# V of three pairs while x arrives, row sums beside weighted V, row 1 in two pieces

## The chip, the cores and the metric

The kernel runs on all 8 cores of one Trainium2 chip, one launch, with no traffic between the cores. Each core works out 128 of the 1024 tokens (and 16 tokens of halo ahead of them), so it computes keys and values of all tokens, queries of its own. The metric is the device time of the slowest core, the median of several runs. TensorE is PE, VectorE DVE, ScalarE ACT, GpSimd POOL, and SyncE (SP) issues nearly all DMAs.

## The reference

Two decoder layers in float32, D = 1024, 1024 tokens, 16 heads of 64. The first has forgetting attention, the second a causal pooling mixer, each followed by a squared-ReLU MLP. What this change touches is the start of the attention:

```python
h = rmsnorm(x, l0_norm_mix)
q, k, v = jnp.split(h @ w_qkv, 3, axis=-1)
log_f = jax.nn.log_sigmoid(h @ w_f + b_f)
cum = jnp.cumsum(log_f, axis=1)
logits = q @ k.T * scale + (cum[query] - cum[key])      # per head, causal
o = softmax(logits) @ v
x = x + o @ w_o
```

## The kernel before

Each engine has its program written out by hand, and semaphores order them. On TensorE the order is: V of the heads of two pairs and the gate columns, while x arrives; keys and queries of head pair 0; then a loop over eight head pairs; then the output product, MLP 0, the pooling layer, MLP 1.

**Exact products.** Products of x with V, K and Q weights are made of three float32r matmuls: high part times high part, low times high, high times low. ScalarE makes the high part (`vg_hi`, `w_hi`, `xg` for x times gain) and VectorE the low part by a subtraction. The contraction is over 8 rows of x (`KD` = 8, 128 channels each, "row k" below), so a group of output columns costs 8 x 3 matmuls.

**While x arrives.** `X_PIECES` lists the DMAs of x: row 0 in three pieces (tokens 512 to 767, 768 to 1023, 0 to 511), then seven whole rows, with the V and gate weights of a row (`w_vg`, 272 columns: 256 of V, 16 of gates) issued behind x of the same row by SP, those of row 0 by ScalarE's queue. For each row and each of eight token tiles there are 3 matmuls with x as the stationary and 272 weight columns as the moving operand, into one bank per tile. ScalarE does for each row: x times gain, high weights, squares of x. VectorE: low part of x, low weights, sum of squares. TensorE starts with `IDLE_FIRST` = 2 idle matmuls (each two passes) and has `IDLE_ROW` = 2 more ahead of the last tile of row 0. In row 7, behind the first tile, eight one-column matmuls sum the squares over the partitions (`stat_full`, L1238).

**Pair loop.** In iteration p TensorE does: `scores(p)` in two halves with half of `keys(p + 1, 0)` behind each, `sums(p - 1)`, `queries(p + 1)`, `keys(p + 1, 1)`, `weighted_values(p - 1)`. Behind pairs 2 and 4 comes a block of V for two more pairs (`values`, 8 tiles x 8 rows x 3 matmuls of 256 columns), and V of the last two pairs is worked in at pair 7. ScalarE moves the scores out (`logits`), takes exponentials (`probs`), splits weights; VectorE takes maxima, subtracts them (`shifted`), adds up the exponentials of eight key tiles (`sums`), inverts the row sums (`inverse_sums`) and scales the output (`attn_out`). The `sums` of TensorE are four passes with a stationary operand of ones, 64 columns wide, which finish the row sums; weighted V has the same shape, keys and queries are 128 wide. All sums but the last write to bank 6, beside the weighted V.

**Weights.** `unit_order` lists all weight units of 512 KB in order of use. SP issues them in that order, each after a wait for its slot: ring A (4 slots of 8 KB per partition) up to the end of V, ring B (16 slots) behind it. `split_until(n)` splits all units up to n.

Of the kernel before, what the change touches and what calls it, by code (L numbers as in the profile page):

```python
# [62 lines left out]
RING_A, RING_B = 4, 16  # L63
# [25 lines left out]
IDLE_FIRST, IDLE_ROW, IDLE_POOL = 2, 2, 1  # L89
# [39 lines left out]
def build(nc, weights, w_vg, x_t, x_own, b_f, gains, pool_scale, key_cols, mask, tri_in, ident_in, band_in, band_halo_in,  # L129
          gain_out, out):  # L130
    ctx = ExitStack()
    with ctx:
# [37 lines left out]
        v_sb = at("values", [P, NT * VQ], F32, VK)  # L170
# [10 lines left out]
        max_tmp = [at(f"max_tmp{i}", [P, NT * Q2 // 2], F32, LP + 18432 + 9216 * i) for i in range(2)]  # L181
# [5 lines left out]
        sum_tmp = at("sum_tmp", [P, NT * Q2 // 2], F32, SC)  # L187
# [36 lines left out]
        ring_a = [ring_slot(f"a{i}", RA + 8 * KB * i) for i in range(RING_A)]  # L224

        a_places = [RA + 8 * KB * ((FIRST_B + i + RING_A - 1) % RING_A) for i in range(RING_A)]
# [4 lines left out]
        slot_q0 = ring_slot("q0", LP + 18432)  # L231

        def slot_of(u):

            if u == 1:
                return slot_q0
            return ring_a[(u + RING_A - 1) % RING_A] if u < FIRST_B else ring_b[(u - FIRST_B) % RING_B]
# [11 lines left out]
        vg_hi_done, vg_lo_done = sem("w_vg_hi"), sem("w_vg_lo")  # L249
        w_in_a = [sem(f"w_in_a{i}") for i in range(RING_A)]  # L250
# [38 lines left out]
        for p in range(PAIRS - 1):  # L289
            proj += [("k", p + 1, 0), ("q", p + 1), ("k", p + 1, 1)]  # L290
            if p in (2, 4):
                proj += [("v", p // 2, t) for t in range(NT)]
        proj += [("v", 3, t) for t in range(NT)]
# [6 lines left out]
        V_PAIR = {1: 2, 2: 4, 3: PAIRS - 1}  # L300
# [13 lines left out]
        PV_BANKS, SUM_BANKS = [6] * (PAIRS - 1) + [4], [6] * (PAIRS - 1) + [5]  # L314
# [5 lines left out]
        def sum_psum(p):  # L320
            return bank(SUM_BANKS[p])[:, QN:Q2]
# [72 lines left out]
        def _(sp):  # L394
            def load_unit(u):

                if u < FIRST_B:
                    if u >= RING_A:
                        sp.wait_ge(*used(u - RING_A))
                    elif u == 1:  # L400

                        sp.wait_ge(sq_done, KD - 1)
                        sp.wait_ge(xg_lo, FIRST_PIECES + KD - 2)
# [3 lines left out]
                    s = w_in_a[(u + RING_A - 1) % RING_A]  # L407
                else:
                    b = u - FIRST_B
                    if b < 2:  # L410
                        sp.wait_ge(*used(u - RING_A))
# [93 lines left out]
        def _(act):  # L505
# [46 lines left out]
            for n, (k, c0, c1) in enumerate(X_PIECES):  # L552
# [6 lines left out]
                if n < FIRST_PIECES - 1:  # L559
                    continue  # L560
# [1001 lines left out]
```

## Time and profile before

| | |
|---|---|
| median of 3 runs | 511.44 us (511.38 to 511.73) |
| the profiled execution | 512.72 us |
| its span, core 1 (slowest) | 510.9 us |
| spans of all cores | 508.5 to 510.9 us |
| PE busy | 499.7 us, 98% |
| PEld / DVE / ACT busy | 449.3 / 247.6 / 246.7 us |
| DMA | 92.10 MB, mean 180 GB/s |

The profile is of one execution, with times in microseconds from the first instruction of the core. A TensorE row of the order of time gives the start, the duration of one or more merged matmuls, the line, and how many; matmuls overlap, so what one costs is read from start to start. "Granted clock" is the share of TensorE's full clock. On core 1, V and gates of the first two pairs run from 5.55 to 37.40 us, the pair loop starts at 51.72 us, and the output product starts at 256.09 us.

### The profile page before, as it was taken

To read this page: it belongs to the slowest core of one execution; us is meant where nothing else is said; L and a number is where in the kernel's file an instruction comes from. 1 tells how busy PE (TensorE), PEld (TensorE's weight loads), DVE (VectorE), ACT (ScalarE), POOL (GpSimd) and SP (SyncE) were. 2 spreads that over 40 slices of the span, in tenths; PEclk is the share of its full clock that TensorE was granted. 3 is DMA by queue.
4 is the path that set the end of the run, shared out by engine and by line. 5 is a ranking of instruction groups with operands and counts; after the bars stand their busy time and mean duration, and the time that the engine had idled before them with its cause. 6 is when DMAs were issued, how large, how long until landed. Compare 5 with 4: busy or idle time off the path is not lost.

```text
span 510.9 us, 8378 instructions; the slowest of 8 cores (508.5 to 510.9 us)
## 1 busy us (share of the span) xinstructions
PE 499.7 (98%) x3540; PEld 449.3 (88%) x3540; DVE 247.6 (48%) x350; ACT 246.7 (48%) x432; POOL 19.3 (4%) x30
## 2 busy tenths in 40 slices
PE   7999999999999999999999999999999999999994
PEld 4998878899888998789999999999999888888883
DVE  2964468531368115575211212110125777898873
ACT  5946874622755236755112000100015689998751
POOL 0000000000000000000000300000000000000000
PEclk9989999999999999999999999999999999999998
DMA  7912412110222012131199999989997499999941
GB/s 191 314 53 83 147 65 83 42 42 0 84 83 81 4 49 75 43 124 42 12 301 329 338 333 317 336 264 301 274 274 220 115 329 336 320 335 337 321 171 41
DMA packets 27428, 92.10 MB, mean 180 GB/s; under 512 B 3584, under 2 KB 5120, under 8 KB 27392
## 3 DMA queue, kind: packets, MB, share of 16 engines
q1 hardware_dynamic: 27104, 91.42, 55.8%
q8 instruction: 28, 0.46, 0.4%
q10 hardware_dynamic: 288, 0.16, 0.1%
q14 instruction: 8, 0.07, 0.0%
HBM read 91.04 MB, written 0.52 MB: 179 GB/s over the span
## 4 chain that ended last, share of the span: by engine, by line
PE 91%; DVE 3%; DMA 2%; ACT 2%; issue 1%; SPq 1%; ACTq 0%
PE acc L1373 12%; PE acc L1309 12%; PE acc L1113 6%; PE acc L1114 6%; PE acc L1115 6%; PE acc L1093 5%; PE acc L1094 5%; PE acc L1095 5%; PE acc L1170 3%; PE acc L1192 3%; PE acc L1284 3%; PE acc L1404 3%; PE acc L1439 3%; PE acc L1437 3%; PE acc L1438 3%; PE acc L1406 3%
## 5 line engine op out<-in xcount | busy, mean ns | idle before, releaser
L767 DVE TENSOR_TENSOR w_lob<-w_rawb,w_hib 128x1024 fp32r<-128x1024 f32 x66 | 76.8, 1220 | 6.3 <-ACT w_hib L516 5.9
L516 ACT ACTIVATE w_hib<-w_rawb 128x1024 fp32r<-128x1024 f32 x66 | 65.1, 1048 | 3.8 <-DMA w_rawb<-in_weights 3.6
L1309 PE MATMUL acc<-mlp_in,w_rawb 128*128 128x144 f32 x512 | 63.0, 286 | 0.0
L1373 PE MATMUL acc<-hidden,w_rawb 128*128 128x144 f32 x512 | 63.0, 286 | 0.0
L1373 PEld LDWEIGHTS acc<-hidden,w_rawb 128*128 128x128 f32 x512 | 62.8, 190 | 0.0
L1309 PEld LDWEIGHTS acc<-mlp_in,w_rawb 128*128 128x128 f32 x512 | 62.9, 190 | 0.0
L589 ACT ACTIVATE logit<-acc,neg_decay_cols,key_scale 128x144 f32<-128x144 f32 x128 | 48.2, 486 | 17.3 <-PE acc L1170 17.2
L1093 PE MATMUL acc<-w_hia,x_gain_parts 128*128 128x256 f32 x192 | 54.8, 286 | 0.0
L1094 PE MATMUL acc<-w_hia,x_gain_parts 128*128 128x256 f32 x192 | 54.3, 283 | 0.0
L1095 PE MATMUL acc<-w_loa,x_gain_parts 128*128 128x256 f32 x192 | 54.3, 283 | 0.0
L1113 PE MATMUL acc<-x_gain_parts,w_hia 128*128 128x512 f32 x128 | 51.6, 403 | 0.0
L1114 PE MATMUL acc<-x_gain_parts,w_hia 128*128 128x512 f32 x128 | 50.1, 391 | 0.0
L1115 PE MATMUL acc<-x_gain_parts,w_loa 128*128 128x512 f32 x128 | 49.9, 389 | 0.0
L530 ACT ACTIVATE values<-acc,rstd_col 128x256 f32<-128x256 f32 x32 | 14.6, 476 | 53.0 <-PE acc L1095 50.4
L767 DVE TENSOR_TENSOR w_loa<-w_rawa,w_hia 128x1024 fp32r<-128x1024 f32 x21 | 25.0, 1220 | 30.8 <-ACT w_hia L516 30.8
L1093 PEld LDWEIGHTS acc<-w_hia,x_gain_parts 128*128 128x128 f32 x192 | 36.8, 192 | 0.9 <-issue 0.6
L1095 PEld LDWEIGHTS acc<-w_loa,x_gain_parts 128*128 128x128 f32 x192 | 36.8, 192 | 0.0
L1094 PEld LDWEIGHTS acc<-w_hia,x_gain_parts 128*128 128x128 f32 x192 | 36.8, 192 | 0.0
L956 DVE TENSOR_TENSOR hidden<-act_sb 128x288 f32<-128x288 f32 x16 | 9.2, 572 | 53.1 <-ACT act_sb L668 53.1
L876 DVE TENSOR_TENSOR logit<-logit,mask 128x32 f32<-128x32 f32 (+1 forms) x16 | 4.5, 323 | 59.3 <-ACT logit L589 59.3
L668 ACT ACTIVATE act_sb<-acc 128x288 f32<-128x288 f32 x16 | 6.6, 411 | 54.5 <-PE acc L1309 54.5
L1113 PEld LDWEIGHTS acc<-x_gain_parts,w_hia 128*128 128x128 f32 x128 | 24.0, 188 | 6.4
(184 smaller groups left out, 878.5 us busy)
## 6 DMA issues: line engine op xcount, KB each, us to landing
w_rawb<-in_weights SPq DMA_DIRECT2D x138, 512.0 KB, 9.1
w_rawa<-in_weights SPq DMA_DIRECT2D x21, 512.0 KB, 3.5
x_stage<-in_x_t SPq DMA_DIRECT2D x7, 512.0 KB, 11.2
w_vg_raw<-in_w_vg SPq DMA_DIRECT2D x7, 136.0 KB, 10.6
residual<-in_x_own SPq DMA_DIRECT2D x1, 576.0 KB, 6.3
w_rawq<-in_weights SPq DMA_DIRECT2D x1, 512.0 KB, 3.8
gain_row<-in_gain_out SPq DMA_DIRECT2D x1, 512.0 KB, 10.0
out<-y_nat SPq DMA_DIRECT2D x2, 256.0 KB, 2.3
```

Source lines behind the costliest of these rows:

```text
L516: act.activation(hi[:, :], raw[:, :], ACT.Copy).then_inc(w_hi, 1)
L589: act.activation(logit[p % 2][:, t * Q2 + half * QN:t * Q2 + (half + 1) * QN], score_psum(t, half), ACT.Identity, bias=ncol[:, t * HEADS + ...
L767: dve.tensor_tensor(lo[:, :], raw[:, :], hi[:, :].bitcast(F32), ALU.subtract).then_inc(w_lo, 1)
L1093: pe.matmul(dst, xg_hi_t(k, t * P, P), hi[:, c], start=(k == 0), stop=False)
L1094: pe.matmul(dst, xg_lo_t(k, t * P, P), hi[:, c], start=False, stop=False)
L1095: mm = pe.matmul(dst, xg_hi_t(k, t * P, P), lo[:, c], start=False, stop=(k == KD - 1))
L1113: pe.matmul(bank(proj_bank(n)), hi[:, w], xg_hi_t(k, c * HALF, HALF), start=(k == 0), stop=False)
L1114: pe.matmul(bank(proj_bank(n)), hi[:, w], xg_lo_t(k, c * HALF, HALF), start=False, stop=False)
L1115: mm = pe.matmul(bank(proj_bank(n)), lo[:, w], xg_hi_t(k, c * HALF, HALF), start=False, stop=(k == KD - 1))
L1170: mm = pe.matmul(score_psum(t, half), k_sb[r, t * P:(t + 1) * P], q_sb[p % 2][r, :], start=True, stop=True)
L1309: mm = pe.matmul(bank(2 * (i % 3) + half, QN), slot_of(u)[0][:, k * P:(k + 1) * P], h_t[:, k * QN:(k + 1) * QN], start=(k == 0), stop=(k = ...
L1373: mm = pe.matmul(bank(DN0_BANKS[j % 2], QN), slot_of(u)[0][:, kk * P:(kk + 1) * P], hid[:, k * QN:(k + 1) * QN], start=(k == 0), stop=(k = ...
```

## The change

- V comes in widths of 384, 384 and 256 columns (pairs 0 to 2, 3 to 5, 6 and 7) instead of four times 256. The start computes 384 columns of V and 16 of gates (`VG` = 400). One block behind pair 2 computes 384 columns, from three units of 128 columns each, whose slots lie side by side; the block behind pair 4 is gone. The last 256 columns are computed at pair 7 as before.
- The weights of a row are issued, and split by ScalarE and VectorE, ahead of the row's x. Those of row 0 are issued by SP behind the first piece of x. Row 1 of x comes in two pieces. Squares of row k - 1 are made behind x of row k. The idle matmuls within row 0 are gone, three instead of two stand ahead of it.
- TensorE's `sums(p - 1)` stand ahead of `weighted_values(p - 1)`, behind `queries` and `keys`, and write to bank 5 behind the columns of the queries; queries and V tiles in that bank wait for the inverse sums. On VectorE the inverse sums of p - 1 follow the sums of p; there are two `sum_tmp` buffers.
- Ring A has five slots; the first two units have slots and semaphores of their own.

```diff
-VQ = 256
-VG = VQ + HEADS
+V_WIDTHS = (384, 384, 256)
+V_FIRST = (0, 3, 6)
+V_BEHIND = 2
+VG = V_WIDTHS[0] + HEADS
-X_PIECES = [(0, HALF, HALF + 2 * P), (0, HALF + 2 * P, T), (0, 0, HALF)] + [(k, 0, T) for k in range(1, KD)]
-FIRST_PIECES = len(X_PIECES) - KD + 1
+X_PIECES = [(0, HALF, HALF + 2 * P), (0, HALF + 2 * P, T), (0, 0, HALF), (1, HALF, T), (1, 0, HALF)]
+X_PIECES += [(k, 0, T) for k in range(2, KD)]
+FIRST_PIECES = 3
-RING_A, RING_B = 4, 16
+RING_A, RING_B = 5, 16
-IDLE_FIRST, IDLE_ROW, IDLE_POOL = 2, 2, 1
+IDLE_FIRST, IDLE_POOL = 3, 1
...
-        if p in (2, 4):
-            order += [("v", p // 2, 0), ("v", p // 2, 1)]
-    order += [("v", 3, 0), ("v", 3, 1)]
+        if p == V_BEHIND:
+            order += [("v", 1, i) for i in range(3)]
+    order += [("v", 2, 0), ("v", 2, 1)]
...
-        PV_BANKS, SUM_BANKS = [6] * (PAIRS - 1) + [4], [6] * (PAIRS - 1) + [5]
+        PV_BANKS = [6] * (PAIRS - 1) + [4]
+        SUM_BANKS = [proj_bank(PROJ["q", p + 2]) for p in range(PAIRS - 2)] + [6, 5]
...
         # SP
-                    if u >= RING_A:
+                    if u >= RING_A + 2:
                         sp.wait_ge(*used(u - RING_A))
...
                     elif b == 2:
 
-                        sp.wait_ge(row_done, 1)
+                        sp.wait_ge(pv_full, V_FIRST[2])
...
             for n, (k, c0, c1) in enumerate(X_PIECES):
+                c = slice(k * VG, (k + 1) * VG)
+                if k and X_PIECES[n - 1][0] < k:
+                    sp.dma_start(vg_raw[:, c], w_vg[k]).then_inc(vg_in[k], 16)
                 sp.dma_start(x_stage[k][:, c0:c1], x_t[k][:, c0:c1]).then_inc(x_in[n], 16)
-                if k:
-                    c = slice(k * VG, (k + 1) * VG)
+                if n == 0:
                     sp.dma_start(vg_raw[:, c], w_vg[k]).then_inc(vg_in[k], 16)
...
         # ScalarE
             for n, (k, c0, c1) in enumerate(X_PIECES):
+                if k and X_PIECES[n - 1][0] < k:
+                    weights_hi(k)
                 act.wait_ge(x_in[n], 16)
                 act.activation(xg[:, k * T + c0:k * T + c1], x_stage[k][:, c0:c1], ACT.Copy, scale=gain_sb[:, k:k + 1]).then_inc(xg_hi, 1)
...
+                if n == 0:
+                    weights_hi(0)
+                if k and (k == KD - 1 or X_PIECES[n + 1][0] > k):
+                    squares(k - 1)
+            squares(KD - 1)
...
-                    split_until(U["k", p + 1] + 3)
+                    split_until(U["k", p + 1] + (4 if p == V_BEHIND else 3))
...
         # VectorE, pairs 2 to 6
-                    inverse_sums(p - 1)
                     q_scaled(p + 1)
                     shifted(p, 0)
                     shifted(p, 1)
-                    split_until(U["k", p + 1] + 3)
+                    split_until(U["k", p + 1] + (4 if p == V_BEHIND else 3))
                     sums(p)
+                    inverse_sums(p - 1)
                     attn_out(p - 1)
...
         # TensorE
+                if proj[n][0] == "q" and proj[n][1] > 2:
+                    pe.wait_ge(inv_done, proj[n][1] - 2)
+                elif proj[n][0] == "v" and proj_bank(n) in SUM_BANKS[:PAIRS - 2]:
+                    pe.wait_ge(inv_done, min(V_PAIR[proj[n][1]], PAIRS - 2))
...
+                if q == 1:
+
+                    dst = dst.rearrange("p (s n) -> p s n", s=3)
+                    slots = parts_a[:, 0:3 * 2048].rearrange("p (s n) -> p s n", s=3)
+                    lo, hi = slots[:, :, k * P:(k + 1) * P], slots[:, :, 1024 + k * P:1024 + (k + 1) * P]
+                    if t == 0 and k == 0:
+                        pe.wait_ge(w_lo, U["v", 1, 2] + 1)
...
                 pe.wait_ge(sum_step, 3 * p + 3)
-                if SUM_BANKS[p] in PV_BANKS[:p]:
+                if p < PAIRS - 2:
+                    pe.wait_ge(q_step, 2 * (p + 2) + 1)
+                if p == PAIRS - 2:
                     pe.wait_ge(o_done, p)
...
-                if n == FIRST_PIECES - 1:
-                    first_row(range(c0 // P, c1 // P - 1))
-                    idle(3, IDLE_ROW, idle_in)
-                    first_row([c1 // P - 1])
-                else:
-                    first_row(range(c0 // P, c1 // P))
-            for k in range(1, KD):
+                first_row(range(c0 // P, c1 // P))
+            for n, (k, c0, c1) in enumerate(X_PIECES[FIRST_PIECES:], FIRST_PIECES):
                 pe.wait_ge(vg_lo_done, k + 1)
                 c = slice(k * VG, (k + 1) * VG)
-                pe.wait_ge(xg_lo, FIRST_PIECES + k)
-                for t in V0_ORDER:
+                pe.wait_ge(xg_lo, n + 1)
+                for t in (t for t in V0_ORDER if c0 <= t * P < c1):
...
             for p in range(PAIRS):
                 scores(p)
                 if p < PAIRS - 1:
-                    if p:
-                        sums(p - 1)
                     queries(p + 1)
                     keys(p + 1, 1)
                     if p:
+                        sums(p - 1)
                         weighted_values(p - 1)
-                    if p in (2, 4):
+                    if p == V_BEHIND:
                         for t in range(NT):
-                            values(p // 2, t)
+                            values(1, t)
```

## Rows read from the trace of the kernel before

**Rows 1.** The page, busy time of each engine, share of the span and instructions.

```profile
PE 499.7 (98%) x3540; PEld 449.3 (88%) x3540; DVE 247.6 (48%) x350; ACT 246.7 (48%) x432; POOL 19.3 (4%) x30
```

**Rows 2.** The view of the cores: span and mean granted clock.

```profile
core 0: 510.7 us, clock 0.996
core 1: 510.9 us, clock 0.994
```

**Rows 3.** Stretches, core 1: us, PE, PEld, DVE, ACT, POOL busy, clock, DMA share, GB/s.

```profile
105.36:128.58 23.22, 23.22 (x194) 23.09 (x193) 4.15 (x6) 5.22 (x9) 0.00 (x0) 1.00 0.03 11
```

**Rows 4.** Order of time, core 1, TensorE, 512 columns; 18 matmuls from first to last.

```profile
419.82 0.39 PE L1405 MATMUL acc<-w_hib,mlp_in_parts 128*128 128x512 f32 x1
...
423.90 0.39 PE L1405 MATMUL acc<-w_hib,mlp_in_parts 128*128 128x512 f32 x1
```

**Rows 5.** Order of time, core 0, TensorE: row 1, stat matmuls, first key matmul.

```profile
12.04 0.39 PE L1229 MATMUL acc<-w_vg_hi,x_gain_parts 128*128 128x272 f32 x1
...
30.60 1.88 PE L1238 MATMUL acc<-ones,x_squares_sum 128*128 128x1 f32 x16
...
35.03 0.39 PE L1113 MATMUL acc<-x_gain_parts,w_hia 128*128 128x512 f32 x1
```

**Rows 6.** Order of time, core 1, TensorE: idle matmuls, third piece of row 0.

```profile
1.55 3.75 PE L1199 MATMUL acc<-idle_operand,ones 128*128 128x512 f32 x4 [1.55 <-POOL idle_operand L464]
...
8.38 0.61 PE L1210 MATMUL acc<-w_vg_hi,x_gain_parts 128*128 128x272 f32 x3 [0.86 <-ACT x_gain_parts L554]
```

**Rows 7.** Order of time, core 1: ScalarE at x rows 1 and 2, then VectorE's three steps.

```profile
9.38 1.15 ACT L554 ACTIVATE x_gain_parts<-x_stage,gains 128x1024 fp32r<-128x1024 f32 x1 [0.20 <-DMA x_stage<-in_x_t]
...
12.67 1.15 ACT L554 ACTIVATE x_gain_parts<-x_stage,gains 128x1024 fp32r<-128x1024 f32 x1 [0.62 <-DMA x_stage<-in_x_t]
...
16.54 1.28 DVE L801 SCALAR_TENSOR_TENSOR x_gain_parts<-x_stage,gains,x_gain_parts 128x1024 fp32r<-128x1024 f32 x1
17.74 0.44 DVE L806 TENSOR_TENSOR w_vg_lo<-w_vg_raw,w_vg_hi 128x272 fp32r<-128x272 f32 x1
18.09 1.22 DVE L797 TENSOR_TENSOR x_squares_sum<-x_squares_sum,x_squares 128x1024 f32<-128x1024 f32 x1
```

**Rows 8.** Core 1: the stretch behind the stat matmuls, and its first key matmul.

```profile
34.00:36.00 2.00, 2.00 (x11) 2.00 (x10) 0.90 (x5) 0.14 (x1) 0.00 (x0) 0.50 0.00 0
...
37.40 0.40 PE L1113 MATMUL acc<-x_gain_parts,w_hia 128*128 128x512 f32 x1
```

**Rows 9.** Order of time, core 1, TensorE, pair 2: keys, sums, queries.

```profile
94.92 0.39 PE L1115 MATMUL acc<-x_gain_parts,w_loa 128*128 128x512 f32 x1
...
95.24 0.47 PE L1149 MATMUL acc<-sum_tmp,ones 128*64 128x144 f32 x4
...
95.64 0.40 PE L1132 MATMUL acc<-x_gain_parts,w_hia 128*128 128x288 f32 x1
...
96.06 0.34 PE L1132 MATMUL acc<-x_gain_parts,w_hia 128*128 128x288 f32 x1
```

**Rows 10.** The same at pair 0, and the wide query matmul three pairs later.

```profile
59.70 0.39 PE L1115 MATMUL acc<-x_gain_parts,w_loa 128*128 128x512 f32 x1
...
60.24 0.34 PE L1132 MATMUL acc<-x_gain_parts,w_hia 128*128 128x288 f32 x1
...
60.98 0.34 PE L1132 MATMUL acc<-x_gain_parts,w_hia 128*128 128x288 f32 x1
```

**Rows 11.** Order of time, core 1, TensorE: sums of pair 7 between weighted V.

```profile
253.78 0.41 PE L1149 MATMUL acc<-sum_tmp,ones 128*64 128x144 f32 x4
254.03 2.13 PE L1192 MATMUL acc<-logit,values 128*64 128x144 f32 x32
```

**Rows 12.** Order of time, core 1, VectorE, pair 2.

```profile
99.05 0.25 DVE L786 TENSOR_TENSOR queries<-acc,q_half 128x144 f32<-128x144 f32 x1
...
102.10 2.35 DVE L767 TENSOR_TENSOR w_loa<-w_rawa,w_hia 128x1024 fp32r<-128x1024 f32 x2
104.37 1.35 DVE L902 TENSOR_TENSOR sum_tmp<-logit 128x1152 f32<-128x1152 f32 x1
```

More of the change, by code:

```diff
@@ L180, in build @@
         logit = [at(f"logit{i}", [P, NT * Q2], F32, LP + 9216 * i) for i in range(2)]
-        max_tmp = [at(f"max_tmp{i}", [P, NT * Q2 // 2], F32, LP + 18432 + 9216 * i) for i in range(2)]
+        max_tmp = [at(f"max_tmp{i}", [P, NT * Q2 // 2], F32, LP + 18432 + 4608 * i) for i in range(2)]
         OT = 180 * KB
@@ L249, in build @@
         vg_hi_done, vg_lo_done = sem("w_vg_hi"), sem("w_vg_lo")
+        w_in_first = [sem(f"w_in_first{i}") for i in range(2)]
         w_in_a = [sem(f"w_in_a{i}") for i in range(RING_A)]
@@ L918, in _ @@
             sums(1)
+            inverse_sums(0)
             attn_out(0)
@@ L1084, in value_step @@
                 n = PROJ["v", q, t]
[L1085 to L1088 removed]
+                dst = bank(proj_bank(n), V_WIDTHS[q])
                 if k == 0:
                     bank_free(n)
[L1091 to L1095 removed]
+                if q == 1:
[4 more added lines that the diff above has]
+                        pe.wait_ge(w_lo, U["v", 1, 2] + 1)
+                else:
+                    u = U["v", 2, k // 4]
+                    c = slice(k % 4 * V_WIDTHS[2], (k % 4 + 1) * V_WIDTHS[2])
+                    lo, hi = (w[:, c] for w in slot_of(u)[1:])
+                    if t == 0 and k % 4 == 0:
+                        pe.wait_ge(w_lo, u + 1)
+                pe.matmul(dst, xg_hi_t(k, t * P, P), hi, start=(k == 0), stop=False)
+                pe.matmul(dst, xg_lo_t(k, t * P, P), hi, start=False, stop=False)
+                mm = pe.matmul(dst, xg_hi_t(k, t * P, P), lo, start=False, stop=(k == KD - 1))
                 if k == KD - 1:
@@ L1184, in weighted_values @@
                 out_v = bank(PV_BANKS[p], QN)
+                g = max(i for i, first in enumerate(V_FIRST) if first <= p)
                 for t in range(NT):
-                    pe.wait_ge(v_done, NT * (p // 2) + t + 1 if p > 1 else NT)
+                    pe.wait_ge(v_done, NT * g + t + 1 if g else NT)
                     if t % 4 == 0:
@@ L1236, in _ @@
                             pe.wait_ge(sq_added, KD - 1)
-                            for n in range(NT):
-                                mm = pe.matmul(bank(V0_ORDER[0])[:, SS + n:SS + n + 1], sq_sum[:, n * P:(n + 1) * P], ones[:, 0:1],
+                            for tile in range(NT):
+                                mm = pe.matmul(bank(V0_ORDER[0])[:, SS + tile:SS + tile + 1], sq_sum[:, tile * P:(tile + 1) * P], ones[:, 0:1],
                                                start=True, stop=True)
@@ L1512, in weight_units @@
     cut = {
-        "v": lambda q, half: tiles(w_qkv[half * HALF:(half + 1) * HALF], 2 * D + q * VQ, VQ),
+        "v": lambda g, i: (tiles(w_qkv, 2 * D + V_FIRST[1] * P + i * P, P) if g == 1 else
+                           tiles(w_qkv[i * HALF:(i + 1) * HALF], 2 * D + V_FIRST[2] * P, V_WIDTHS[2])),
         "k": lambda p: tiles(w_qkv, D + p * P, P),
```

135 lines of the change are left out of this document (68 added, 67 removed).

## The prediction

> **What bounds the kernel.** I read the page first, then the waits of TensorE, then its order of time around each edit. The page shows TensorE busy for 499.7 of 510.9 us, with VectorE and ScalarE at half that [rows 1]. In such a profile a shorter wait elsewhere buys nothing: what counts is TensorE's own work, its restarts and its few gaps. The span is that of core 1; core 0 ends only 0.2 us before it [rows 2]. The slowest core sets the time, so every sum below is made for core 0 too. The execution took 512.7 us, 1.8 us around its span, and lies 1.3 us over the median of 511.4; I take the change in span as the change in the median.
>
> **What a matmul costs by its width.** Each later V block has 192 matmuls of 256 columns and takes 23.22 us up to the first score matmul, so 0.1204 us a matmul, after 0.1 us for the turn to the scores [rows 3]; there are two such blocks ahead of the last pair. A 512-column matmul takes 4.08 us / 18 = 0.2267 us [rows 4]. The line through both has a slope of 0.415 ns a column and about 13.4 ns that come with each matmul, whatever its width. It gives 0.1736 us for 384 columns and 0.180 us for 400. In the start, core 0 takes from 12.04 to 30.60 us for 147 matmuls of 272 columns, 0.1263 us each, where the line has 0.127 [rows 5].
>
> **V in three widths.** Columns stay the same: 272 + 3 x 256 = 1040 before, 400 + 384 + 256 = 1040 after. Each width has 8 tiles x 8 rows x 3 products = 192 matmuls, so there are 192 fewer, and the pure saving in work is 192 x 13.4 ns = 2.6 us. Where it lands: the V blocks behind pairs 2 and 4 (2 x 23.2 us) become one of 23.2 + 192 x 0.0532 = 33.45 us. That is -12.95 us in the pair loop, with the turn of one block. The last block keeps its 256 columns.
>
> The Trainium skill's page "TensorE: Matmul & The Clock Gate" (section "Wait — 56ns, not 53.3ns?") gives a full-clock start-to-start of N / 2.4 GHz plus about 2.5 ns. By it 192 fewer matmuls would save an estimated 0.5 us instead of 2.6. The 512-column rows stand against it, with 226.7 ns where it has some 216.
>
> **The start.** Before, core 1 runs the first row in pieces, with a pause before the third (8.38 us), and puts a filler of idle matmuls ahead of the last tile; on core 0 row 1 begins at 12.04 us and keys(0, 0) at 35.03 us [rows 5, 6]. From the stat matmuls at 30.60 to the keys there are 21 matmuls (2.65 us) and 1.78 us for the stat.
>
> After, I follow row 0 piece by piece. The idle matmuls ahead of it grow from 4 passes, 3.75 us at the slow start [rows 6], to 6, so they end some 0.9 to 1.7 us later, near 6.5 us. Tiles 4 to 7 then need 12 x 0.18 = 2.2 us, to 8.7 us. The third piece is there at about 8.6 us (8.38 and 0.2 for 64 KB more of weights ahead of it). All four of its tiles take 2.2 us, so row 0 ends at 10.8 to 11.2 us. Row 1's first half has weights of 200 KB each for rows 0 and 1, and 768 KB of x, ahead of or in it: 1168 KB. Row 1 of before had 512 + 136 + 512 = 1160 KB, and its scaling on ScalarE began at 9.38 us [rows 7]. So the half lands at the same moment, but costs half a row on ScalarE and VectorE, about 0.72 and 0.75 us, with its weights already split: ready at 10.9 us. I take 11.2 us for row 1, where before had 12.04. From there 168 matmuls x 0.180 = 30.2 us and 1.8 us of stat: keys begin at 43.2 us. On core 0 that is **+8.2 us**.
>
> What must hold for this: the other engines keep up. VectorE needs 1.28 + 0.44 + 1.22 us a row [rows 7], after some 3.1 with 400 columns of weights, and ScalarE less; TensorE's row grows to 24 x 0.180 = 4.3 us. Before, 3.0 us stood against 3.0, now there is slack. SP issues each weight DMA one place earlier, 64 KB larger, and w_vg[0] moves from ScalarE's queue to the second place of SP's; the DMA then has 712 KB a row, at some 300 KB/us 2.4 us, again under 4.3. Only row 2 is near: on core 1 its x was there at 12.67 us [rows 7]; 328 KB more ahead of and with it add 1.1 us, scaling 2.5 us, so 16.3 us against a need at 11.2 + 4.3 = 15.5 us. Up to 1 us may be lost there on cores whose x comes late; core 0 had its row 1 0.2 us earlier already, and I charge it nothing. The squares, a row later, end near 32 us, and the stat matmuls need them only at 38 us; before, TensorE waited about 0.3 us for them on core 1.
>
> **Clock.** On core 1 the granted clock is at 0.50 (1.2 of 2.4 GHz) in 34 to 36 us, after the stat matmuls, whose one column leaves TensorE nearly idle [rows 8]; its keys start at 37.40 us [rows 8], 2.4 us after core 0's. These 2 us at half clock alone cost 1 us, with their edges some 1.5. The same stat stands in the new kernel, so a core can be hit again for as much; I count none, as core 0 ends as late without it, and a hit on core 0 would give 506.5, inside the range.
>
> **Sums beside weighted V.** At p = 2 the last 512-column key matmul starts at 94.92, the sums at 95.24, the queries at 95.64, their second wide matmul at 96.06: 1.14 us [rows 9]. At p = 0, where no sums stand between, the same ends lie at 59.70 and 60.24 us: 0.54 us [rows 10]. So sums there cost 0.60 us, most of it two changes of the matmul's shape. Between two weighted V, which have the shape of the sums, they cost 0.25 us (253.78 to 254.03) [rows 11]. Six pairs (sums of 0 to 5) save 0.35 us each: **-2.1 us**. The sums now wait for the first step of q_scaled of the pair two on, which begins at 99.05 us [rows 12], while TensorE comes to them near 103 us; with weighted V alone queued behind them nothing is lost. The inverse sums go behind VectorE's sums, 1 us later; their readers (attn_out, the queries two pairs on, the second V tile in bank 5) come at least 0.5 us later than that.
>
> **One new wait.** V of pairs 3 to 5 needs all three split units at its first matmul. VectorE ends its subtractions of max_all at 102.1 us and splits two units to 104.37 us [rows 12]; a third makes it 105.45 us. TensorE comes there at 105.36 - 0.35 = 105.0 us. That is **+0.45 us** (none if VectorE is quicker, 1 us if the third split also holds up the query halves). Ring A with five slots and the units' new waits release loads earlier, and o2's slot is loaded at pair 6 instead of early; the output product begins only 30 us after that. These cost nothing as long as the weights land within those margins, and 1.6 us a unit if not.
>
> **The sum** for core 0: +8.2 - 12.95 - 2.1 + 0.45 = -6.4 us. For core 1, with keys at 37.40 us before because of the clock, and up to 1 us late in row 2, it is about -7.5 us, so core 0 sets the end. 511.4 - 6.4 = **505.0 us**.
>
> **Rivals.**
> - *x feeds the longer rows late.* Not only row 2 but the first halves wait for DMA, as w_vg[0] is now behind x in one queue and all cores read at once. TensorE then loses 1 to 3 us in the start, with 2 us 507.0. For it speaks that before had its only data waits just there; against it that every row now gives the DMA 1.3 us more.
> - *The fixed part is not per matmul.* If the 13.4 ns went with columns, equal columns would give equal time and the 2.6 us are lost: 507.6. The page quoted above pulls that way. The rows at 256, 272 and 512 columns lie on one line with an intercept, which speaks against it.
> - *The sums save nothing*, since the shape change only moves: 507.1. Against it, at 253.78 there is no gap.
> - *Strided operands, slower.* V of three pairs reads its moving operand in three pieces from three ring slots. The only strided moving operand of before is the wide query matmul: a pair of it (288 columns) and a 144-column one takes 0.74 / 3 = 0.247 us [rows 10], where the line has 0.134 + 0.073 = 0.207. If these 0.040 us are the price of the stride, 192 of them cost 7.7 us: 512.7 us, slower. It decides from 6.4 / 192 = 0.033 us each. Against it: the stat matmuls of one column take 1.88 / 16 = 0.12 us each [rows 5], so a narrow matmul cannot be left sooner than about 0.11 us, and 0.134 + 0.11 = 0.244 explains the pair without any stride.
> - *Better than the sum*: x early, no wait for the third split, core 0's losses in the tail gone: 503.2.
>
> **Numbers.** Forecast 0.58 (its own range 503.8 to 506.3), x late 0.14, fixed part 0.06, sums 0.06, better 0.09, strided 0.05, a mix near no change 0.02. The 80% range goes from 503.2 to 507.6. A change under 0.2% (1 us) can't be told from none here: faster 0.92, same 0.03, slower 0.05.
>
> **What would show it.** The 400-column matmuls at 0.180 us and the 384-column ones at 0.174 us start to start; keys(0, 0) near 43 us on all cores; one V block of 33 us and none behind pair 4; from the last key matmul to the second wide query matmul 0.54 us in all pairs; a wait of about half a microsecond for w_lo ahead of V. I am wrong if TensorE waits for x_gain_parts beyond row 2, or if the 384-column matmuls take over 0.2 us.

## The result, and the profile after

The changed kernel takes 505.86 us (median, 505.85 to 506.41) where the one before takes 511.41 us beside it: a ratio of 0.989, 95% interval 0.9875 to 0.991, so some 5.5 us less. Forecast were 505.0 us and 503.2 to 507.6. Cores that ran at a lower clock, and the times of executions that had such cores, are left out here and below (with the one of the changed kernel, 556.9 us, its median is 506.13 us), which leaves w1_behind, row1_whole and w0_act below without a time; what is left is called undisturbed. The profiled execution took 506.41 us.

The page, busy time of each engine, against [rows 1]:

```profile
PE 491.5 (97%) x3346; PEld 445.7 (88%) x3346; DVE 250.4 (50%) x350; ACT 243.1 (48%) x424; POOL 19.3 (4%) x30
```

TensorE is 8.2 us less busy, and of its records 194 are gone (192 V matmuls and two idle passes). The cores, against [rows 2]:

```profile
core 0: 503.0 us, clock 0.995
...
core 6: 504.6 us, clock 0.995
```

The slowest core is now core 6, and the page, like all that follows where no core is named, is of core 6. The spans of the eight cores run from 503.0 to 504.6 us. What TensorE waited for (us in total, times, longest):

```profile
PE acc L1268 <- DVE x_gain_parts L832: 2.3, 1, 2.3
PE acc L1243 <- POOL idle_operand L478: 1.5, 1, 1.5
PE acc L1213 <- ACT logit L613: 0.8, 2, 0.6
PE acc L1134 <- DVE w_parts_a L791: 0.5, 1, 0.5
```

Two of these core 1 of before did not have: 2.3 us at the first matmul of row 1, and 0.5 us ahead of the V block. Here is TensorE's order of time, which answers to [rows 5, 6 and 8]:

```profile
9.85 0.89 PE L1260 MATMUL acc<-w_vg_lo,x_gain_parts 128*128 128x400 f32 x4
13.06 0.42 PE L1268 MATMUL acc<-w_vg_hi,x_gain_parts 128*128 128x400 f32 x1 [2.32 <-DVE x_gain_parts L832]
...
39.87 1.84 PE L1277 MATMUL acc<-ones,x_squares_sum 128*128 128x1 f32 x16
41.57 0.43 PE L1268 MATMUL acc<-w_vg_hi,x_gain_parts 128*128 128x400 f32 x1
...
45.51 0.39 PE L1154 MATMUL acc<-x_gain_parts,w_hik 128*128 128x512 f32 x1
```

and the same first matmul of row 1 on core 0:

```profile
10.99 0.42 PE L1268 MATMUL acc<-w_vg_hi,x_gain_parts 128*128 128x400 f32 x1
```

Read three stretches from it. Row 1 starts at 13.06 us on core 6, at 10.99 us on core 0, and at 11.87 us in the mean of eight cores. From there to the keys it is 32.45 us on core 6, and within 0.02 us of that on six others (32.73 on core 0). From the keys to the first matmul of the output product it is 204.2 us on every core. So what differs between cores is almost only the start of row 1. Worked out the same way from both traces:

| us | before, core 1 | after, core 6 | before, mean of 8 | after, mean of 8 |
|---|---|---|---|---|
| keys(0, 0) start | 37.40 | 45.51 | 35.49 | 44.35 |
| keys to output product | 218.69 | 204.24 | 218.69 | 204.22 |
| output product to end | 254.8 | 254.8 | 255.5 | 255.0 |
| span | 510.9 | 504.6 | 509.7 | 503.6 |

The pair loop gains 14.5 us and the start gives 8.1 to 8.9 back. The V block, as a stretch (us, PE, PEld, DVE, ACT, POOL busy, clock, DMA share, GB/s), against [rows 3]:

```profile
113.38:146.86 33.48, 33.48 (x192) 33.23 (x192) 5.97 (x7) 5.97 (x9) 0.00 (x0) 1.00 0.00 0
```

One block of 33.48 us stands for two of 23.22: 12.96 us less. Around pair 2, TensorE's order of time, against [rows 9 and 11]:

```profile
102.68 0.39 PE L1156 MATMUL acc<-x_gain_parts,w_loa 128*128 128x512 f32 x1
...
103.22 0.34 PE L1173 MATMUL acc<-x_gain_parts,w_parts_a 128*128 128x288 f32 x1
...
110.41 0.47 PE L1192 MATMUL acc<-sum_tmp,ones 128*64 128x144 f32 x4
110.71 2.13 PE L1236 MATMUL acc<-logit,values 128*64 128x144 f32 x32
113.38 0.41 PE L1134 MATMUL acc<-w_parts_a,x_gain_parts 128*128 128x384 f32 x1 [0.54 <-DVE w_parts_a L791]
```

From the last key matmul to the second wide query matmul it is 0.54 us where it was 1.14, and the sums cost 0.30 us (110.41 to 110.71) ahead of weighted V. Behind it is the new wait for the third split unit.

Why row 1 is late on core 6 stands in the order of ScalarE there:

```profile
9.62 0.54 ACT L571 ACTIVATE w_vg_hi<-w_vg_raw 128x400 fp32r<-128x400 f32 x1 [1.45 <-DMA w_vg_raw<-in_w_vg]
11.41 1.37 ACT L583 ACTIVATE x_gain_parts<-x_stage,gains 128x512 fp32r<-128x512 f32 x2 [1.24 <-DMA x_stage<-in_x_t]
```

and the second of these rows on core 0:

```profile
9.34 1.43 ACT L583 ACTIVATE x_gain_parts<-x_stage,gains 128x512 fp32r<-128x512 f32 x2 [0.68 <-DMA x_stage<-in_x_t]
```

All three wait for DMA. On both cores the two halves of row 1 are scaled one directly behind the other (x2); what differs is that on core 6 the first half is there 2.1 us later. VectorE follows (12.16 us), TensorE at 13.06. In the mean of eight cores ScalarE starts on row 1 at 10.22 us, where before it did at 9.19 us. What the DMAs moved on core 6 in that time:

```profile
4.00:6.00 2.00, 2.00 (x6) 1.04 (x5) 1.01 (x3) 1.38 (x3) 0.00 (x0) 1.00 1.05 165
6.00:8.00 2.00, 1.97 (x11) 1.64 (x10) 0.38 (x1) 0.55 (x1) 0.00 (x0) 1.00 0.79 154
8.00:10.00 2.00, 1.68 (x9) 1.64 (x10) 0.75 (x1) 0.55 (x2) 0.00 (x0) 1.00 0.91 295
10.00:12.00 2.00, 0.74 (x5) 0.41 (x3) 0.57 (x1) 0.76 (x2) 0.00 (x0) 1.00 1.03 336
```

The engines are 79 to 105% busy at 154 and 165 GB/s, and then move 295 and 336. In the mean of eight cores they move 155 GB/s in 4 to 6 us and 157 in 6 to 8 us, where the kernel before had 160 and 229.

### The profile page after: what moved, and what is told of

It reads as the page before. It is cut to its first block, busy times and chain, and to the rows that moved or that the text cites. A ratio compares the mean times of both kernels' runs of the same rounds, so it can differ in the third digit from the quotient of the medians.

```text
span 504.6 us, 7976 instructions; the slowest of 8 cores (503.0 to 504.6 us)
## 1 busy us (share of the span) xinstructions
PE 491.5 (97%) x3346; PEld 445.7 (88%) x3346; DVE 250.4 (50%) x350; ACT 243.1 (48%) x424; POOL 19.3 (4%) x30
## 4 chain that ended last, share of the span: by engine, by line
PE 92%; DVE 2%; ACT 2%; DMA 2%; issue 1%; SPq 0%; POOL 0%; ACTq 0%
PE acc L1411 12%; PE acc L1347 12%; PE acc L1154 6%; PE acc L1155 5%; PE acc L1156 5%; PE acc L1134 4%; PE acc L1135 4%; PE acc L1136 4%; PE acc L1213 3%; PE acc L1322 3%; PE acc L1442 3%; PE acc L1477 3%; PE acc L1475 3%; PE acc L1444 3%; PE acc L1443 3%; PE acc L1476 3%
## 5 line engine op out<-in xcount | busy, mean ns | idle before, releaser
L1134 PE MATMUL acc<-w_parts_a,x_gain_parts 128*128 128x384 f32 (+1 forms) x128 | 39.9, 312 | 0.5 <-DVE w_parts_a L791 0.5
L1135 PE MATMUL acc<-w_parts_a,x_gain_parts 128*128 128x384 f32 (+1 forms) x128 | 39.5, 309 | 0.0
L1136 PE MATMUL acc<-w_parts_a,x_gain_parts 128*128 128x384 f32 (+1 forms) x128 | 39.5, 308 | 0.0
L547 ACT ACTIVATE values<-acc,rstd_col 128x384 f32<-128x384 f32 (+1 forms) x24 | 12.5, 547 | 42.8 <-PE acc L1136 40.9
L1154 PE MATMUL acc<-x_gain_parts,w_parts_a 128*128 128x512 f32 x80 | 32.4, 405 | 0.0
L1155 PE MATMUL acc<-x_gain_parts,w_parts_a 128*128 128x512 f32 x80 | 31.3, 392 | 0.0
L1156 PE MATMUL acc<-x_gain_parts,w_parts_a 128*128 128x512 f32 x80 | 31.1, 389 | 0.0
L791 DVE TENSOR_TENSOR w_parts_a<-w_rawa,w_parts_a 128x1024 fp32r<-128x1024 f32 x15 | 17.9, 1219 | 21.2 <-ACT w_parts_a L532 21.2
L620 ACT ACTIVATE logit<-logit 128x1152 f32<-128x1152 f32 x16 | 18.6, 1168 | 20.2 <-DVE logit L917 19.6
L706 ACT ACTIVATE residual_squares<-residual 128x144 f32<-128x144 f32 x8 | 2.6, 323 | 51.1 <-DVE residual L1007 51.1
L1475 PE MATMUL acc<-w_hib,hidden_parts 128*128 128x512 f32 x64 | 25.6, 400 | 0.0
L1442 PE MATMUL acc<-w_hib,mlp_in_parts 128*128 128x512 f32 x64 | 25.4, 397 | 0.0
## 6 DMA issues: line engine op xcount, KB each, us to landing
w_rawk<-in_weights SPq DMA_DIRECT2D x1, 512.0 KB, 14.1
```

The source lines that it names most:

```text
L791: dve.tensor_tensor(lo[:, :], raw[:, :], hi[:, :].bitcast(F32), ALU.subtract).then_inc(w_lo, 1)
L1134: pe.matmul(dst, xg_hi_t(k, t * P, P), hi, start=(k == 0), stop=False)
L1135: pe.matmul(dst, xg_lo_t(k, t * P, P), hi, start=False, stop=False)
L1136: mm = pe.matmul(dst, xg_hi_t(k, t * P, P), lo, start=False, stop=(k == KD - 1))
L1154: pe.matmul(bank(proj_bank(n)), hi[:, w], xg_hi_t(k, c * HALF, HALF), start=(k == 0), stop=False)
L1155: pe.matmul(bank(proj_bank(n)), hi[:, w], xg_lo_t(k, c * HALF, HALF), start=False, stop=False)
```

## Experiments

Two questions were open: why row 1 starts late and unevenly, and whether the gain of the pair loop splits as the prediction has it. On the first, one theory is that what is queued ahead of row 1 (its weights, then x) makes it late; the rival is that everything in flight shares the DMA engines, so that rows issued behind row 1 delay it too. All edits are to the changed kernel.

**w1_behind.** Weights of row 1 behind its first half of x, in SP, ScalarE and VectorE.

```diff
-                if k and X_PIECES[n - 1][0] < k:
+                if k > 1 and X_PIECES[n - 1][0] < k:
...
-                if n == 0:
+                if n in (0, FIRST_PIECES):
```

> The weights of row 1 are issued and split behind the first half of x row 1 instead of ahead of it. In the changed kernel the first matmul of row 1 starts at 10.99 to 13.06 us by core (mean 11.9), and cores 1, 2, 4, 5, 6, 7 wait 0.8 to 2.3 us for it. Theory A (a transfer lands when the bytes ahead of it in the queue are through): 200 KB fewer ahead of the half, so it lands about 0.7 us earlier, the weights become the last input, and row 1 starts 0.3 us earlier in the mean, 11.6 us. Rival B (transfers in flight share the engines, the place in the queue hardly counts): the mean stays within 0.2 us, or gets later since the weights' split now comes last. Time 505.6 by A, 506.1 or more by B.

Read on cores 0 to 3. Row 1 starts at 11.07 us in the mean (10.42 to 11.59) where the changed kernel has 11.62 on the same cores, but then TensorE waits at row 2; core 0's:

```profile
PE acc L1268 <- DVE x_gain_parts L832: 0.6, 1, 0.6
```

Row 1 to keys grows from 32.4 us to between 33.0 and 33.3 us, and keys start at 44.25 us against 44.13. What the first half gains the rest loses, and the order of these two transfers is not what makes the start late. But place in the queue counts: with 200 KB fewer ahead of the half, ScalarE starts on it at 8.79 us in the mean of eight cores, where five profiles with the changed start (after, sums_back, split_early, after_again, idle2) have 9.62 to 10.22 us. For this moment all eight cores are read, here and in w0_act, as no granted clock fell there before 11 us.

**hold_row2.** Row 2 and all behind it are issued only when the first half of row 1 has landed.

```diff
+                if n == FIRST_PIECES + 2:
+                    sp.wait_ge(x_in[FIRST_PIECES], 16)
```

> SP issues the weights and x of row 2 and all later ones only when the first half of x row 1 has landed, so that nothing of row 2 is in flight beside it. Theory A (place in the queue decides): row 1 starts at the same mean of 11.9 us. Rival B (what is in flight beside it slows it): row 1 starts 0.5 to 1 us earlier, near 11.1 us. By both row 2 then waits, as its x is issued some 9 us in and needs about 4 us: TensorE waits 1 to 3 us there, and the kernel gets that much slower.

All eight cores are read. Row 1 starts at 11.19 us in the mean and at 11.50 at the latest, where the changed kernel has 11.87 and 13.06 (and 11.29 to 11.81 and 11.76 to 12.94 in three other profiles with its start, below). ScalarE starts on row 1 at 9.49 us in the mean and 9.85 at the latest, against 9.62 to 10.22 and 10.10 to 11.41 in the five profiles. Nothing ahead of row 1 was altered, so this speaks for rows in flight behind it as a part of the delay, of some half a microsecond in the mean and more on the slowest core; as the spread of the five is as large, one profile doesn't show it. But row 2 now comes late. Core 0, its wait, and the clock (the last column but two) and DMA of the stretches behind it:

```profile
PE acc L1270 <- DVE x_gain_parts L834: 2.4, 2, 2.2
```

```profile
18.00:20.00 2.00, 1.85 (x9) 1.88 (x10) 2.00 (x4) 1.89 (x3) 0.00 (x0) 0.83 1.00 277
20.00:22.00 2.00, 2.00 (x8) 1.98 (x7) 2.00 (x3) 1.50 (x3) 0.00 (x0) 0.50 0.95 318
```

Keys start at 45.98 us in the mean; the spans are 503.4 to 507.1, the time 508.95 us.

**row1_whole.** Row 1 in one transfer.

```diff
-X_PIECES = [..., (1, HALF, T), (1, 0, HALF)]
-X_PIECES += [(k, 0, T) for k in range(2, KD)]
+X_PIECES = [...]
+X_PIECES += [(k, 0, T) for k in range(1, KD)]
```

> Row 1 of x comes in one transfer again; all else as changed. Theory A: the whole row lands 0.8 us after the first half did, and scaling and low part take 0.4 and 0.5 us more, so row 1 starts 1.7 us later, mean 13.6 us, and the kernel takes 507.5. Rival B (both halves land nearly together, as on core 6, where ScalarE scales them back to back): only the 0.9 us of the engines are added, 12.8 us and 506.8.

Row 1 starts at 12.95 us in the mean of cores 0 to 3 (13.28 over all eight), between what the two theories give. Keys start at 45.39 us on cores 0 to 3, 1.3 later than with two pieces. With its weights ahead of it, row 1 gains more than a microsecond by being cut in two (1.9 us in the spans of all executions, below).

**w0_act.** Weights of row 0 back on ScalarE's queue.

```diff
-                if n == 0:
-                    sp.dma_start(vg_raw[:, c], w_vg[k]).then_inc(vg_in[k], 16)
...
+            act.dma_start(vg_raw[:, 0:VG], w_vg[0]).then_inc(vg_in[0], 16)
```

> The weights of row 0 are issued by ScalarE's queue beside the gains, as before the change, instead of by SP behind the first piece of x. Theory: it moves x pieces 2 and 3 and row 1 ahead by one issue (0.47 us) and leaves the bytes the same, so the mean start of row 1 moves by at most 0.3 us and the time stays at 506.1 within 0.3 us. If the move to SP's queue was what made row 1 late (my rival on late x), row 1 starts near 11.2 us and the time falls by 0.7 us.

On cores 0 to 3 row 1 starts at 11.06 us and keys at 43.69 us, 0.4 earlier, but the first V matmul comes at 5.97 to 6.95 us where it was 5.31 to 6.02, and core 2 waits 0.7 us at row 2. In the mean of eight cores ScalarE starts on row 1 at 9.27 us, under all five profiles with the changed start (9.62 to 10.22). So the move into SP's queue makes x of row 1 later, by some 0.7 us, which is what the rival on late x said. To the end it cost nothing that shows: the spans of all executions are 503.3 us in the mean with these weights on ScalarE's queue and 503.4 without (below).

**sums_back.** The part on the sums undone, everything else as changed.

```diff
-        SUM_BANKS = [proj_bank(PROJ["q", p + 2]) for p in range(PAIRS - 2)] + [6, 5]
+        SUM_BANKS = [6] * (PAIRS - 1) + [5]
...
+                    if p:
+                        sums(p - 1)
                     queries(p + 1)
                     keys(p + 1, 1)
                     if p:
-                        sums(p - 1)
                         weighted_values(p - 1)
```

> Undoes the sums part alone: TensorE's sums stand ahead of the queries again, in bank 6, and VectorE's inverse sums ahead of q_scaled. My theory: two changes of the matmul's shape come back in pairs 1 to 6, 0.35 us each, so from the first key matmul to the output product it takes 204.2 + 2.1 = 206.3 us, and from the last key matmul to the second wide query matmul 1.14 us where the changed kernel has 0.54. As the inverse sums (1.05 us on VectorE) are ahead of the splits again, the wait for the third split grows too, from 0.5 us to about 0.2 + 0.5 us. Rival (the sums part gives nothing): 204.2 us within 0.3.

507.14 to 508.35 us (median 507.87), before 512.11 beside it, ratio 0.9918 (0.9901 to 0.9934). Its order of time at pair 2, TensorE of core 6:

```profile
101.94 0.39 PE L1152 MATMUL acc<-x_gain_parts,w_loa 128*128 128x512 f32 x1
102.26 0.47 PE L1186 MATMUL acc<-sum_tmp,ones 128*64 128x144 f32 x4
102.66 0.40 PE L1169 MATMUL acc<-x_gain_parts,w_parts_a 128*128 128x288 f32 x1
...
103.08 0.34 PE L1169 MATMUL acc<-x_gain_parts,w_parts_a 128*128 128x288 f32 x1
```

The 1.14 us of [rows 9] are back. Keys to output product takes 206.09 us on all cores, 1.87 more; the wait ahead of V is 0.30 instead of 0.54 us, so the sums alone are worth 2.1 us. The wait was expected to grow to 0.7 us and shrank: on core 6, reckoned from the first key matmul, TensorE comes to V 0.7 us later and the last split ends only 0.5 us later.

**split_early.** Two of the three V units are split an iteration earlier, on ScalarE behind `k_part(2, 1)` and on VectorE behind `attn_out(0)`.

```diff
             k_part(2, 1)
+            split_until(U["v", 1, 1] + 1)
...
             attn_out(0)
+            split_until(U["v", 1, 1] + 1)
```

> Two of the three V units of pairs 3 to 5 are split at the end of pair 1, where ScalarE and VectorE are idle, so pair 2 splits one instead of three. My theory: the wait of 0.5 us ahead of V (TensorE on VectorE's low parts) is gone, and from the first key matmul to the output product it takes 203.7 instead of 204.2 us on every core; the other waits of the pair loop stay. Rival: the wait only moves, to the second V tile, which needs the inverse sums of pair 1; then 204.2 us stay.

505.35 to 505.54 us, ratio 0.9872 (0.9852 to 0.9892). The first V matmul of core 6 has no wait any more:

```profile
112.41 0.44 PE L1136 MATMUL acc<-w_parts_a,x_gain_parts 128*128 128x384 f32 x1
```

Keys to output product falls to 203.64 us on every core, 0.58 less. The wait was real, and moving the split costs nothing elsewhere.

**start_before.** The start in its former order (row 1 whole, weights behind x, squares in the same row, row 0's weights by ScalarE's queue), but with 400 columns and the new idle matmuls.

```diff
-                if k and X_PIECES[n - 1][0] < k:
-                    sp.dma_start(vg_raw[:, c], w_vg[k]).then_inc(vg_in[k], 16)
                 sp.dma_start(x_stage[k][:, c0:c1], x_t[k][:, c0:c1]).then_inc(x_in[n], 16)
-                if n == 0:
+                if k:
                     sp.dma_start(vg_raw[:, c], w_vg[k]).then_inc(vg_in[k], 16)
...
-                if k and (k == KD - 1 or X_PIECES[n + 1][0] > k):
-                    squares(k - 1)
+                if n >= FIRST_PIECES - 1:
+                    squares(k)
```

> Widths, blocks and sums as changed, but the start in the order of before: row 1 whole, weights of a row behind its x on every engine and queue, those of row 0 by ScalarE's queue, squares in the same row. Theory: TensorE's row of 4.3 us gives every later row its time either way, so only row 1 counts. Its x lands 0.7 us earlier than with weights ahead, but the whole row and its weights take 1.15 + 1.28 + 0.57 us on the engines with the weights last, so row 1 starts at 12.6 to 13.6 us, 1.1 to 1.7 us later than changed (mean 11.9), as much as with row 1 whole (13.3). Rival (the order ahead matters in every row): waits of TensorE also in rows 2 and 3, and from row 1 to the first key matmul more than 33 us instead of 32.4.

507.10 and 507.28 us, ratio 0.9906 (0.9886 to 0.9926). Row 1 starts at 12.29 us in the mean (12.6 to 13.6 was expected), but within 11.91 to 12.78; keys at 44.76 (slowest 45.25). Now the weights come last, on core 6:

```profile
PE acc L1262 <- DVE w_vg_lo L822: 1.9, 1, 1.9
```

In four profiles with the changed start (after, sums_back, split_early, after_again) keys start at 44.35, 43.85, 44.24 and 44.38 us, mean 44.2, and on the slowest core at 45.51, 44.42, 45.15 and 45.44. So the reordering, with row 1 in two, brings 0.6 us in the mean (0.7 in the spans of all executions, below) and hardly 0.1 on the slowest core of these profiles, and rows as wide as these need no new order to keep TensorE fed: from row 1 on it waits for nothing here either (32.46 us to the keys).

**idle2.** `IDLE_FIRST` 2 instead of 3.

```diff
-IDLE_FIRST, IDLE_POOL = 3, 1
+IDLE_FIRST, IDLE_POOL = 2, 1
```

> Two idle matmuls ahead of row 0 as before, instead of three. The changed kernel's first V matmul starts at 5.3 to 6.0 us by core, right behind the idle ones on those at 6.0. Theory: the first matmul moves to 4.9 to 5.8 us, but row 1 hangs on its x on six of eight cores, so keys start at most 0.2 us earlier in the mean, and no core's granted clock falls, since the rows follow on. Rival: with less work ahead the clock is still low in row 0, its matmuls take twice as long, and row 0 ends later than row 1's x, by up to 1 us.

506.17 to 507.22 us, ratio 0.9898 (0.9884 to 0.9913): no better. V starts at 4.9 to 5.3 us, row 1 at 11.57 in the mean, so the third idle matmul only fills time in which x is awaited. On core 3 row 1 waited 2.39 us and then ran at half clock; its stretches and first matmuls:

```profile
12.00:14.00 2.00, 1.68 (x5) 1.70 (x6) 1.38 (x3) 2.00 (x4) 0.00 (x0) 0.56 0.96 309
14.00:16.00 2.00, 2.00 (x8) 1.98 (x8) 1.54 (x3) 2.00 (x4) 0.00 (x0) 0.58 0.99 337
```

```profile
12.32 0.67 PE L1268 MATMUL acc<-w_vg_hi,x_gain_parts 128*128 128x400 f32 x1 [2.39 <-DVE x_gain_parts L832]
12.79 0.54 PE L1269 MATMUL acc<-w_vg_hi,x_gain_parts 128*128 128x400 f32 x1
13.12 0.54 PE L1270 MATMUL acc<-w_vg_lo,x_gain_parts 128*128 128x400 f32 x1
```

Matmuls stand 0.333 us apart there instead of 0.18, and row 1 to keys takes 33.98 us, 1.5 more.

**after_again.** The changed kernel once more, on another chip, for the spread of its start.

> The changed kernel once more, for the spread of the start. In three executions with its start (the changed kernel, sums_back, split_early) row 1 began at 10.8 to 13.1 us, mean 11.66 over 24 cores, its slowest core at 11.8 to 13.1. My theory is that this spread, set by DMA, decides the time beyond fixed stretches: 32.4 us from row 1 to the first key matmul where no row waits, 204.2 to the output product, 255 to the end. So each core's span is row 1 + 491.7 us within 0.5, and the kernel takes 506.1 us. Rival (the tail varies as much, as on core 0 of the kernel before): spans do not follow row 1.

Row 1 starts at 11.18 to 12.94 us, mean 11.76. Keys to output product is 204.22 us again, and an undisturbed core's span is its start of row 1 and about 491.7 us (12.66 and 504.5, 12.94 and 504.7, 11.21 and 502.6). The one time is 506.4 us. Over the four profiles named above, the mean of eight starts lies between 11.29 and 11.87 us, so a difference of half a microsecond between two such means shows nothing.

The undisturbed cores of all executions, not only of the profiled ones, give a steadier figure. Their mean span in us (cores with a granted clock of 0.99 or more), and how many cores it is taken over (the kernel before has 508.9 to 509.3 on the three chips of the experiments):

| changed (both) | w1_behind | w0_act | row1_whole | sums_back | split_early | start_before | idle2 | hold3_early | hold2_early | hold3_idle2 |
|---|---|---|---|---|---|---|---|---|---|---|
| 503.4 (50) | 503.3 (24) | 503.3 (38) | 505.3 (26) | 505.1 (30) | 502.8 (30) | 504.1 (36) | 503.4 (32) | 503.1 (32) | 503.0 (26) | 503.2 (30) |

**hold3_early, hold2_early, hold3_idle2.** split_early, and row 2 onwards held until an earlier point: the third piece of row 0, or the second; the last one with `IDLE_FIRST` 2 too.

```diff
+                if n == FIRST_PIECES + 2:
+                    sp.wait_ge(x_in[2], 16)
```

> Two edits on the changed kernel: two of three V units are split at the end of pair 1, and SP issues row 2 and later rows only when the third piece of row 0 has landed (about 7.3 us) instead of at 4 us, so that less is in flight beside row 1. If transfers in flight share the engines, row 1 starts near 11.2 us in the mean and below 11.8 us on the slowest core, as with the full hold, while row 2 waits at most 0.5 us. From the first key matmul to the output product 203.6 us. Together 504.7 us, 1.4 less than changed. If place in the queue decides, row 1 stays at 11.7 (13.0 on the slowest), and it takes 505.5, as split_early alone.

> The same, but the hold ends with the second piece of row 0 (about 5 us). If the engines are shared: row 1 between the two, 11.4 us in the mean and 12.3 on the slowest core, with no wait at row 2; 505.0 us. If place decides: 505.5.

> hold3_early with two idle matmuls ahead instead of three, so that row 0 can begin 0.6 us sooner. If x of row 1 alone decides when row 1 starts, it gives the time of hold3_early within 0.3 us. If row 0 had become the bound there (row 1 directly behind row 0 on most cores), it is 0.3 us faster. On cores whose granted clock falls to half after the idle matmuls it costs up to 1.7 us.

| | row 1, mean and latest | keys, mean and latest | times, ratio (95%) |
|---|---|---|---|
| split_early | 11.81, 12.71 | 44.24, 45.15 | 505.35 to 505.54, 0.9872 (0.9852 to 0.9892) |
| hold3_early | 11.19, 12.12 | 44.41, 45.62 | 505.94 to 507.69, 0.9891 (0.9867 to 0.9916) |
| hold2_early | 11.65, 12.46 | 44.25, 44.90 | 505.29 and 505.55, 0.9869 (0.9845 to 0.9893) |
| hold3_idle2 | 11.40, 11.92 | 44.47, 45.58 | 506.25 to 507.12, 0.9893 (0.9873 to 0.9912) |

Holding row 2 until the third piece starts row 1 0.6 us sooner, and loses that again in row 2 (waits of up to 1.5 us on core 0, where at most 0.5 was expected), so that the 504.7 us hoped for did not come; held less long it does nothing that shows. ScalarE starts on row 1 at 9.54 and 9.71 us in the mean in the two profiles that hold until the third piece, and at 9.91 in the other. The two best versions, split_early and hold2_early, lie 0.3 to 0.6 us under the changed kernel's median of 505.86, and their spans 0.6 and 0.4 us under its 503.4, which is about what the split gives.

## Why the prediction was right, and where it missed

**The pair loop, right term by term.** V in three widths: -12.96 us measured, -12.95 forecast; 384 columns cost (33.48 - 0.1) / 192 = 0.1739 us, forecast 0.1736. The sums: -2.1 us forecast and measured (sums_back). The new wait: 0.54 us, forecast 0.45 (split_early takes it away and 0.58 with it). Together -14.5 us, forecast -14.6.

Two slips in the sum change little. The line through 120.4 ns at 256 columns and 226.7 at 512 has 14.1 ns that come with each matmul, not 13.4, so 192 fewer save 2.7 us, not 2.6. And 23.22 + 192 x 0.0532 is 33.43, not 33.45.

Two rivals fall by the same rows. That the fixed part is not per matmul would have left a block of 384 x 0.1204 x 3/4 = 34.7 us (3/4 of the columns at equal time a column), and that strided operands cost 0.040 us each one of 41 us; it took 33.48. By the Trainium skill's "TensorE: Matmul & The Clock Gate" (section "Wait — 56ns, not 53.3ns?") a 384-column matmul would be an estimated 162.5 ns; the trace has 173.9 and disagrees. The sums do save what they were charged: the 0.60 us between keys and queries went, and the 0.25 to 0.30 us beside weighted V came. The Trainium skill's "TensorEngine Tiling (Array Packing)" (section "Key Properties") says that changing the tiling mode drains TensorE. The trace agrees that such a change costs time, with 2.1 / 6 = 0.35 us for each trip into the 64-column shape and back that is saved; whether a drain is what takes it no row shows.

**The start, mis-sized.** Forecast was keys at 43.2 us on core 0 and near 43 on all cores, +8.2. Measured: 43.72 on core 0 and 43.72 to 45.51 on all, +8.9 in the mean. Two terms of it missed.
- *"So the half lands at the same moment."* It did not: ScalarE starts on it at 10.22 us in the mean and 11.41 on core 6, where before had 9.19 and core 1's 9.38. So the mean core starts row 1 at 11.87 us and the slowest at 13.06, forecast 11.2. The prediction set 1168 KB against 1160, but of before's 1160 KB the 136 of row 0's weights went by ScalarE's queue; in SP's own queue it is 1168 KB against 1024. The profiles fit that count roughly: the three with row 0's weights on ScalarE's queue (before, w0_act, start_before) have 9.19 to 9.27 us, the five with the changed start 9.62 to 10.22, w1_behind, with 968 KB, 8.79, and row1_whole, with 1424, 10.66. Rows in flight behind row 1 probably add to it: the three profiles that held them off until the third piece or later have 9.49 to 9.71 us. The DMA engines also moved only 165 and 154 GB/s on core 6 in 4 to 8 us, where the prediction reckoned with some 300 KB/us. Why one core gets its half 2 us after another, no run tells.
- *400 columns at 0.180 us.* That is what the matmuls take in rows 4 and 5; those of rows 2, 3 and 6 take 0.183 on every core, the mean from 13.06 to 39.87 us being 26.81 / 147 = 0.1824. Row 1 to keys is 32.45 us, forecast 32.0. That adds 0.4 us.

The rival *x feeds the longer rows late* was thus half right: what comes late is the first half of row 1, while the rows behind it lose no more than 0.3 us on any core of the profile after. "Up to 1 us in row 2" did not come. Its reason, `w_vg[0]` in SP's queue, is borne out by w0_act.

**"So core 0 sets the end."** It did not: it was the first to end, 503.0 us. Core 0's span fell by 7.7 us, forecast 6.4. In its profile before stood a wait in MLP 1 that no core has now:

```profile
PE acc L1437 <- DVE hidden_parts L1020: 1.2, 3, 0.6
```

Its way from the output product to the end fell from 257.0 to 255.1 us. The sum counted this wait as part of the kernel; it was part of one execution. The slowest core now is the one whose row 1 comes last. On it the start is 2.3 us later than the sum has it (45.51 against 43.2), and the rest behind the output product 2.2 us shorter (254.8 against core 0's 257.0): that the slowest span of the profile fell by 6.3 us, as forecast, is luck.

**"I take the change in span as the change in the median."** This step failed, by 1.3 us (510.9 against the 509.6 worked out below), more than the 0.9 us by which the time lies above the forecast. Span fell by 6.3 us (510.9 to 504.6), forecast 6.4; the medians fell by 5.5. In 13 undisturbed executions of before that were timed beside the experiments the time is 1.8 us above the slowest span, so a median of 511.4 means a slowest span of 509.6. The profiled execution had 510.9, as core 1 lost time to half clock and core 0 in MLP 1. A change takes nothing off losses that a median execution doesn't have. Against the profiled execution itself the sum gives 512.7 - 6.4 = 506.3 us, and the profiled execution after took 506.4; in that sum the start that was priced too low and the chance losses that went away cancel. The median execution after has its slowest span at 504.0 us, 5.6 less than 509.6.

**Clock.** No core of the profile after has a lower clock behind the stat matmuls (1.00 on all eight from 41 to 45 us), where core 1 of before had 0.50 [rows 8]. In the other profiles five more cores, all of them at 0.81 at the time, went to 0.50 some 2 to 4 us after the first stat matmul (as core 6 of w0_act, stat at 42.04 us, 0.50 from 45.7 to 49.1). On most cores none follows; that the one column is the reason, as the prediction has it, is argued and not shown.

## What to carry to other kernels

Read the fixed part of a matmul from two widths in the trace: fewer and wider ones, and keeping shapes together, paid here to a tenth of a microsecond. Make the sum for the core and execution that the median stands for; what one profiled core lost by chance is not there to be won. Where a start is fed by DMA, forecast the slowest of the cores, not the typical one, and cut the first transfers small. Counting the bytes ahead of a transfer in its own queue fitted the starts here better than counting those of all queues.

## Hardware behaviour that was not expected

- **Behind a wait of 2.2 to 2.5 us the granted clock was at half in some cases.** It was on core 3 of idle2 and on cores 0 and 5 of hold_row2 (0.50 in 20 to 22 us), each time for some 1.5 us lost beyond the wait. It was not on core 6 of the changed kernel (2.3 us), on cores 2 and 7 of hold_row2 (2.2 and 2.3) or on cores 0 and 1 of row1_whole (2.6).
- **DMA engines are busy at half the rate in the start.** On core 6 they move 165 and 154 GB/s in 4 to 8 us at a share of 1.05 and 0.79, and 295 to 336 in 8 to 12 us. Before, it was 160 GB/s in 4 to 6 us too (mean of eight cores, share 0.95). A landing time reckoned with 300 KB/us from 4 us on is too early.
- **Three ring slots as one moving operand cost nothing**: 0.1739 us for 3 x 128 columns, on the line of the contiguous widths.
- **The same 400-column matmul takes 0.180 or 0.183 us**, the former in rows 4 and 5, the latter in rows 2, 3 and 6, alike on all eight cores of the changed kernel. Why stays open.
- **The time is not always 1.8 us above the slowest span**: so it was in all undisturbed executions of before and in the three of the changed kernel timed beside it, but 1.8 to 3.0 us in those of the experiments (3.0 in one of idle2, 2.8 in one of start_before, 2.5 in after_again). Why stays open too.
